# Thirty-two more bytes of padding ahead of the weight rings and gated outputs of a two-block transformer kernel

**Profile.** The page is one execution under the profiler, slowest core; times in us unless marked ns, Lnnn a source line. Parts: engine busy times, 40 slices in busy tenths (PEclk is TensorE's granted clock), DMA queues, the critical chain, the costliest instruction groups (busy, mean ns, idle before and its releaser), DMA issues.

```text
span 1622.5 us, 20099 instructions
## 1 busy us (share of the span) xinstructions
PE 1584.3 (98%) x7432; PEld 1203.4 (74%) x7432; DVE 840.6 (52%) x1456; ACT 583.8 (36%) x963; POOL 547.1 (34%) x239
## 2 busy tenths in 40 slices
PE   7999989999999999999999999999999999999997
PEld 5888769886888888987887767888877885444543
DVE  6447586135645557354668686344243644433434
ACT  4127454334322225325533343343243333112213
POOL 4441226731444444851433124455424410000000
PEclk9999999999999999999999999999999989999998
DMA  5331224522223233531223013334312449999991
GB/s 188 96 99 40 78 78 130 163 85 71 92 91 101 95 96 99 168 118 41 79 78 91 27 52 97 100 125 128 97 52 92 153 179 368 417 423 422 421 418 68
DMA packets 52787, 235.94 MB, mean 145 GB/s; under 512 B 6240, under 2 KB 7136, under 8 KB 48096
## 3 DMA queue, kind: packets, MB, share of 16 engines
q1 hardware_dynamic: 48960, 222.60, 38.9%
q0 software_dynamic: 2016, 7.34, 1.1%
q10 hardware_dynamic: 1728, 4.87, 0.9%
HBM read 230.59 MB, written 4.19 MB: 145 GB/s over the span
## 4 chain that ended last, share of the span: by engine, by line
PE 90%; DVE 5%; ACT 2%; issue 1%; DMA 0%; SPq 0%; DVEq 0%; ACTq 0%
PE G L1804 69%; PE O L1804 7%; PE S L1804 6%; PE TR L1804 4%; PE TR L1914 2%; PE G L2376 1%; DVE sq L1056 1%; DMA w_ring<-in_stream_dram 0%; ACT hi_ring L572 0%; DVE U L1027 0%; DVE arena L1205 0%; DVE sumsq L1126 0%; DVE arena L1200 0%; DVE arena L1426 0%; DVE U L1781 0%
## 5 line engine op out<-in xcount | busy, mean ns | idle before, releaser
L537 POOL TENSOR_TENSOR lo_ring<-w_ring,hi_ring 128x1024 fp32r<-128x1024 f32 x219 | 533.4, 2437 | 775.2 <-ACT hi_ring L572 774.8
L572 ACT ACTIVATE hi_ring<-w_ring 128x1024 fp32r<-128x1024 f32 x219 | 231.2, 1058 | 577.8 <-PE G L1804 573.7
L1804 PE MATMUL G<-xa_hi,hi_ring 128*128 128x512 f32 x928 | 375.6, 405 | 9.8 <-DVE xa_lo L1118 9.6
L1804 PE MATMUL G<-xa_hi,lo_ring 128*128 128x512 f32 x928 | 362.4, 391 | 0.0
L1804 PE MATMUL G<-xa_lo,hi_ring 128*128 128x512 f32 x928 | 362.1, 390 | 0.0
L1804 PEld LDWEIGHTS G<-xa_hi,hi_ring 128*128 128x128 f32 x928 | 174.9, 188 | 48.2 <-issue 12.2
L1804 PEld LDWEIGHTS G<-xa_lo,hi_ring 128*128 128x128 f32 x928 | 174.9, 188 | 38.0 <-issue 2.6
L1804 PEld LDWEIGHTS G<-xa_hi,lo_ring 128*128 128x128 f32 x928 | 174.6, 188 | 37.1
L1804 PE MATMUL G<-yb_hi,hi_ring 128*128 128x512 f32 x388 | 153.4, 395 | 4.1 <-ACT arena L670 2.2
L1804 PE MATMUL G<-yb_hi,lo_ring 128*128 128x512 f32 x388 | 151.1, 389 | 0.0
L1804 PE MATMUL G<-yb_lo,hi_ring 128*128 128x512 f32 x388 | 151.0, 389 | 0.0
(11 more groups left out here) (350 smaller groups left out, 2503.0 us busy)
## 6 DMA issues: line engine op xcount, KB each, us to landing
w_ring<-in_stream_dram SPq DMA_DIRECT2D x219, 512.0 KB, 3.5
arena<-in_w_gu_dram SPq DMA_DIRECT2D x16, 2048.0 KB, 11.5
ex_rings<-in_w_dn_dram SPq DMA_DIRECT2D x40, 512.0 KB, 15.2
ex_low<-in_w_gu_dram SPq DMA_DIRECT2D x8, 2048.0 KB, 17.8
ex_rings<-in_w_gu_dram SPq DMA_DIRECT2D x8, 2048.0 KB, 15.4
arena<-in_w_dn_dram SPq DMA_DIRECT2D x16, 512.0 KB, 13.7
sq<-in_w_dn_dram SPq DMA_DIRECT2D x8, 512.0 KB, 17.3
X<-in_x_in_dram SPq DMA_DIRECT2D x8, 256.0 KB, 5.8
```

Of the source, the lines that this page charges most:

```text
L537: nc.gpsimd.tensor_tensor(lo_ring[:, s, :], w_ring[:, s, :], hi_ring[:, s, :], ALU.subtract).then_inc(low, 1)
L572: nc.scalar.activation(hi_ring[:, m % RING, :], w_ring[:, m % RING, :], ACT.Copy).then_inc(high, 1)
L1804: return nc.tensor.matmul(*args, **kw)
```

**Timings so far.**

- median of 3 runs: 1624.59 us (1622.58 to 1625.92)
- profiled execution: 1624.31 us, span 1622.5 us
- PE busy: 1584.3 us, 98%
- DVE / ACT / POOL busy: 840.6 / 583.8 / 547.1 us
- DMA moved: 235.94 MB, mean 145 GB/s
- chain that ended last: PE 90%, DVE 5%, ACT 2%

**Reference program.**

```python
hcat = xn @ w_in                                   # first block, even layer: 1024 x 3328
y = jnp.concatenate([ya * jax.nn.silu(ag), yb * jax.nn.silu(bg)], axis=-1)
return y @ w_out
...
gb, gc, u, gate = jnp.split(xn @ w_in, 4, axis=-1) # odd layer
...
y = gb * conv * jax.nn.silu(gate)
return y @ w_out
...
q = (xn @ wq); k, v = jnp.split(memn @ wkv, 2, axis=-1)   # memory attention, then o @ wo
...
merged = (gates[:, :, 0] * (y_pool @ w_br_pool[l]) + gates[:, :, 1] * (y_mla @ w_br_mla[l])
          + gates[:, :, 2] * (y_mem @ w_br_mem[l]))
x = x + merged @ w_out[l]
...
a = jax.nn.silu(xb @ w_gate_e[e]) * (xb @ w_up_e[e])      # each expert, on its tokens
return a @ w_down_e[e]
```

**Change tried.**

`line_b`, a buffer that nothing reads or writes and that lies ahead of the rings, grows from 16 to 24 float32 for each partition, that is from 64 to 96 bytes. Everything that is declared after it begins 32 bytes further on: `w_ring`, `hi_ring`, `lo_ring`, `yb_lo`, `yb_hi`, and `ex_rings`, `ex_low`, `ex_raw`, which use the same space later. What is declared before it (`X`, `xa`, `cm`, `U`, `arena`, `sq` and the rest) stays.

```diff
-        sb("line_b", [P, HALF_LINE])
+        sb("line_b", [P, HALF_LINE + 8])
```

**Outcome.** New time over old: 1.0144, so slower.

The changed kernel takes 1648.0 us (median of 4 runs, 1646.34 to 1649.92) against 1624.79 us for the kernel before (4 runs, 1622.58 to 1625.92): 23 us slower, a ratio of 1.0144 with a 95% interval of 1.0131 to 1.0157. The profiled execution took 1647.7 us, with a span of 1645.9.

A forecast was written before the change was run, and what follows sets the result against it. The prediction took TensorE to bound the kernel almost everywhere. It summed 1624.6 + 0 us, with a little weight on a gain of 1 or 2 ns a product, to 1623 us, range 1608 to 1631.

The forecast's parts named there:

- What bounds the kernel: Whole kernel: TensorE bounds it almost everywhere, busy 278.3 of 292 us in the expert stage; only a single instruction's or transfer's price matters.
- Which products are touched: One-pass products: 2,784 of xa and a ring, 924 of cm, about 3,800 in all; 388 x 3 of yb aren't.
- The step that failed: One-pass products: at most 11 of 227 ns are overhead a better placing could take, upper bound 42 us; likeliest 0 ns.
- the products of yb and of xa had one pace before: Both take 0.68 us for three, though padding sets only one kind's distance; taken as weak evidence against a placing effect.
- The term mis-sized: About 3,800 one-pass products whose operands lie differently to one another: 0 ns change each as likeliest, 1 ns being 3.8 us.
- The 11 ns: Overhead in a 227 ns product: 256 to 512 columns grows 283 to 391 ns, so 512 columns are worth about 216.
- The way to slower that it named: Expert stage: DMA writes beginning on an odd 32 bytes cost 5% more, 240 us of loads grow by 12, giving 1633 us.
- What the splits did: ACT's and GpSimd's splits take 1.06 and 2.44 us a unit against TensorE's 5.4; a tenth's change would stay hidden.

**Why the prediction was wrong.**

**Main cause, shown.** The kernel became 23 us slower because the weight rings moved by 32 bytes and the activations `xa` and `cm`, which they are multiplied with, did not. One-pass products of 512 columns whose operands begin apart modulo 128 bytes went from 227 to 233 ns from start to start; a block of three, which shares one 128 x 128 piece of the weights, went from 680 to 701 ns. The 2,784 products of xa and a ring account for 18.3 us of the 21.7 us that TensorE was busy longer. With the same 32 bytes put ahead of every buffer, so that all lay equally displaced, the kernel took 1626.9 us beside 1625.7 for the kernel before. With the rings alone displaced it took 1654.1, with the gated outputs `yb` alone 1633.8: the price appears where rings and activations lie apart, and doesn't follow any one buffer.

**What bounds the kernel: right.** The prediction had TensorE as the bound and said that only the price of a single instruction could matter. The busy time of TensorE grew by 21.7 us and the span by 23.4; the rest is waiting. TensorE's waits for VectorE's sums of squares went from 1.2 to 3.6 us, and the additions behind them from 65.6 to 70.0. So some 2 us of the 23 are not the price of products. Why those additions took longer was not tried; with the padding grown by 96 bytes in place of 32 they took 65.5.

**Which products are touched: right.** It named the 2,784 products of xa and a ring and the 924 of cm and a ring, and left out the 1,164 of yb and a ring, because both of their operands move together. The trace shows this: in the rows of modelled durations 397 ns for xa (391 and 390 before) and 391 for yb (389 before), whose pace from start to start stayed at 227 ns. Of those with cm, the 480 of only 256 columns hardly paid.

**The step that failed: reading the overhead as a room for gain only.** The prediction took the part of a product's 227 ns that its columns don't explain, at most 11 ns, as what a better placing could win, and put the price of a worse placing at zero. It held against an effect that the products of yb and of xa had one pace before. That comparison was empty: the rings, xa and yb all began at a multiple of 128 bytes, so both kinds had a distance of 0, and neither showed what another distance costs. The sizes of the declared buffers, rounded up to 32 bytes, give these places, and the prediction hadn't worked them out. With them, the change reads as leaving the one distance for which the trace has a price. The term mis-sized is 3,800 products times 0 ns; measured, it is about 6 ns each for the 3,324 among them that have 512 columns, some 20 us. The 11 ns themselves were taken from modelled durations (283 and 391 ns). The starts, 120 and 227 ns apart, give 107 ns for 256 columns and so 13 ns in place of 11, which changes nothing in the argument.

**The way to slower that it named did not happen.** It feared that DMA writes which begin on an odd 32 bytes cost 5% more in the expert stage, 12 us of loads, most of it exposed. The same 240 us of that stage show 410 GB/s before and 412 after, and the kernel with everything displaced by 32 bytes, where the loads into the moved buffers have the same targets as in the changed one, took 1626.9 us beside 1625.7.

**What the splits did: right.** ScalarE's and GpSimd's work on the moved rings kept its length: 1,058 and 2,437 ns an instruction before, 1,059 and 2,437 after.

**What stays open.** How the reads meet inside TensorE's path to the buffers isn't seen in any record. With `lo_ring` alone displaced, the ring that gives the weights of one product in three, the kernel took 1650.9 us beside 1626.5, and a block took 700 ns for xa and for yb, the same as with all three loads displaced. In the rows the product that streams while lo_ring's weights load grew most (by 10 ns for xa, 11 for yb). The product that keeps these weights did not grow for xa and grew by 6 for yb. This speaks for stream and neighbouring weight load as a pair that counts, but not as the only one, and not for a price for each pair. The Trainium skill, on the page "SBUF — State Buffer", section "Who interferes with whom", gives TensorE two read ports that are independent, one for the moving operand and one for weight loads. By that, the place of one operand relative to the other would not change the time; these runs don't agree, with 227 ns at a distance of 0 and 233 at 32, and the measurement decides.

**What to carry to other kernels.**

When a kernel is bound by one-pass float32 products that stream while the next weights load, work out where each buffer begins modulo 128 bytes and keep the two operands of a product at the same place (a multiple of 256 bytes apart is what these runs show to be good); padding that pushes one of them off cost nearly 3% of each 512-column product here, and it shows in the length of the products and not as a wait. Displacing one of the two weight buffers cost a block of three as much (700 ns in place of 680) as displacing both. Small buffers take 32 bytes at least in this program, so the declared sizes can't just be added up. Before one reads "both kinds have the same pace" as proof that placing doesn't matter, the two kinds have to differ in their placing. To test a suspected alignment, move everything by the same amount as well as one buffer: that tells distance from absolute start in one run.

**What the runs showed of the hardware that was not expected.**

- Of the distances tried, only 0 modulo 128 was good. 32, 64 and 96 bytes apart gave ratios of 1.0144, 1.0139 and 1.0120, with intervals that overlap. All the good distances were multiples of 256 as well, so the period may be 128 or 256 bytes.
- The price comes by the block: 680 ns for three products with nothing apart, 700 or 701 with one load of three apart or with all three.
- The absolute start made next to no difference at 32 bytes: ratio 1.001 (1.000 to 1.002) with all buffers displaced.
- Products that use other shapes or precision did not pay, or hardly. Those of cm and a ring with 256 columns took 283 to 290 ns before and 285 to 293 after in the rows, and from start to start 120 ns before and 117 after; the full-precision ones of 512 columns stayed at 592 ns. The 256 products of yb and cm in the expert stage went from 0 to 32 bytes apart and their rows rose only from 418 and 393 to 420 and 395 ns. Their pace was slower than that of the others to begin with (median 232 ns from start to start, against 227); why was not tried.
